# Position rows by an indicator matmul, normalisers stored once, w_out in pieces, z and w_down loaded during the up-projection

### What is the reference?

```python
xs = x_sample + _grid_posemb(T)          # row part: channels 0..1023, column part: channels 1024..2047
mod = silu(cond) @ w_ada + b_ada         # sh1, sc1, g1, sh2, sc2, g2
h = layernorm(x) * (1 + sc1) + sh1
q, k, v, o, gates, fr, ga, gb = split(h @ w_in)
hm, C, n, m = mlstm_bidir(...)           # 4 heads, chunks, forward and backward; C (256x256) and n (256) are outputs
hm = sigmoid(o) * head_norm(hm)
fr = real(fft2(fr))
mixed = sigmoid(ga) * (hm @ w_br_m) + sigmoid(gb) * (fr @ w_br_f)
x = layernorm(ALPHA * x + g1 * (mixed @ w_out))
u = (layernorm(x) * (1 + sc2) + sh2) @ w_up          # then a conv of width 3 over the tokens
x = layernorm(ALPHA * x + g2 * ((silu(gate) * val) @ w_down))
```

### What does the change do?

The row part of the position embedding is no longer broadcast by DMA. The 32 different rows are loaded three times, split into three bf16 parts (prow3, 96 partitions), and a matmul with a 0/1 matrix (rowind) puts the rows of a tile into PSUM; VectorE adds them to the tile, GpSimd adds the column part only. Statistics and transposes of the first tiles move to later blocks of w_ada; ScalarE takes all evictions of transposes and of q and k of head 0, and the order of the units of that stage is new. The normaliser n of each finished context state is copied into nst; one transpose and one store write all of them at the end of the heads. w_out is loaded in 16 pieces, one behind each w_br load. Three quarters of the first pair's z and a second quarter of w_down are loaded before the up-projection's tail, the last two quarters of w_down at its last matmul, and the first unit of the down-projection uses the other four PSUM banks.

```diff
     xn = [over("xn%d" % b, [128, D], BF16, wo_at + b * 4096) for b in range(2)]
-    prow = [over("prow%d" % b, [128, 1024], F32, (wo_at + 8192, late_at, late_at + 4096)[b]) for b in range(3)]
+    rowind = over("rowind", [96, 32, 64], BF16, wo_at + 8192)
+    prowf = over("prowf", [96, 1024], F32, late_at)
+    prow3 = over("prow3", [96, 1024], BF16, late_at + 4096)
...
     def sp_first(sp, hold):
         for c in range(2):
             sp.dma_start(out=condS[:, c, :], in_=cond[c].rearrange("(p k) -> p k", k=16)).then_inc(*L_cond.up(c, 16))
         sp.dma_start(out=badaR[:], in_=b_ada.rearrange("(j p) -> j p", p=128)).then_inc(*L_bada.up(0, 16))
+        for part in range(3):
+            sp.dma_start(out=prowf[part * 32:(part + 1) * 32, :],
+                         in_=posemb.rearrange("(r c) d -> r c d", c=64)[:, 0, 0:1024]).then_inc(*L_pr.up(part, 16))
         for i in range(NT):
-            b, p3 = i % 5, i % 3
+            b = i % 5
             if i == 5:
                 hold.wait_ge(*P.of(("ada", 13)))
             if i >= 5:
                 hold.wait_ge(*S.of(("xn", i - 5)))
             sp.dma_start(out=xt[b][:], in_=x_rows(i)).then_inc(*X[b].up(i, 16))
...
-            if i < 16:
-                if i >= 3:
-                    hold.wait_ge(*G.of(("xpos", i - 3)))
-                for r in range(2):
-                    sp.dma_start(out=prow[p3][r * 64:(r + 1) * 64, :],
-                                 in_=posemb[(2 * i + r) * 64, 0:1024].partition_broadcast(64)).then_inc(*PO[p3].up(i, 16))
...
+        g.memset(rowind[:], 0.0).then_inc(*G.up())
+        for part in range(3):
+            hold.wait_ge(*G.now())
+            g.affine_select(out=rowind[:], in_=rowind[:], pattern=[[-1, 32], [0, 64]], compare_op=ALU.not_equal, fill=1.0,
+                            base=-32 * part, channel_multiplier=1).then_inc(*G.up("rowind"))
+
+        def add_col(i):
             b = i % 5
             hold.wait_ge(*X[b].of(i))
-            hold.wait_ge(*PO[i % 3].of(i))
-            g.tensor_tensor(out=xt[b][:, 0:1024], in0=xt[b][:, 0:1024], in1=prow[i % 3][:], op=ALU.add).then_inc(*G.up())
             hold.wait_ge(*L_pc.of(0))
             g.tensor_tensor(out=xt[b][:, 1024:2048], in0=xt[b][:, 1024:2048], in1=pcol[:], op=ALU.add).then_inc(
-                *G.up(("xpos", i)))
+                *G.up(("xcol", i)))
...
     def t_evac(i, hb):
 
-        return V if (hb == 0 and i % 2 == 1) else S
+        return S
...
+    def row_bank(i):
+
+        return 2 if i < 6 else 4
+
+    def row_table(dve, hold):
+
+        hold.wait_ge(*L_pr.of(2))
+        dve.tensor_copy(out=prow3[:], in_=prowf[:]).then_inc(*V.up())
+        for part in (1, 2, 2):
+            sl = slice(part * 32, part * 32 + 32)
+            hold.wait_ge(*V.now())
+            dve.tensor_tensor(out=prowf[sl, :], in0=prowf[sl, :], in1=prow3[sl, :], op=ALU.subtract).then_inc(*V.up())
+            hold.wait_ge(*V.now())
+            dve.tensor_copy(out=prow3[sl, :], in_=prowf[sl, :]).then_inc(*V.up("prow3"))
+
     def dve_stat1(dve, hold, i):
         b, mv = i % 2, mv1[i % 4]
+        hold.wait_ge(*X[i % 5].of(i))
         if i < 16:
-            hold.wait_ge(*G.of(("xpos", i)))
-        else:
-            hold.wait_ge(*X[i % 5].of(i))
+            hold.wait_ge(*P.of(("row", i)))
+            for c2 in range(2):
+                xc = xt[i % 5][:, c2 * 512:(c2 + 1) * 512]
+                dve.tensor_tensor(out=xc, in0=xc, in1=PS[row_bank(i) + c2][:, :], op=ALU.add).then_inc(*V.up(("xrow", i)))
+            hold.wait_ge(*V.now())
         for c4 in range(4):
+            if c4 == 2 and i < 16:
+                hold.wait_ge(*G.of(("xcol", i)))
...
+        row_table(dve, hold)
...
-            if blk < 5:
-                dve_stat1(dve, hold, blk)
-            if 5 <= blk < 9:
-                ev_tr(dve, V, hold, blk - 5)
+            if 3 <= blk < 8:
+                dve_stat1(dve, hold, blk - 3)
...
+    def pe_row(pe, hold, i):
+        if i > 0:
+            hold.wait_ge(*V.of(("xrow", i - 1)))
+        else:
+            hold.wait_ge(*V.of("prow3"))
+            hold.wait_ge(*G.of("rowind"))
+        for c2 in range(2):
+            mm = pe.matmul(PS[row_bank(i) + c2][:, :],
+                           lhsT=rowind[:].rearrange("p a b -> p (a b)")[:, i * 128:(i + 1) * 128],
+                           rhs=prow3[:, c2 * 512:(c2 + 1) * 512], start=True, stop=True)
+        mm.then_inc(*P.up(("row", i)))
...
-            if 4 <= blk < 8:
-                pe_tr1(pe, hold, blk - 4)
+            if 4 <= blk < 8 or blk == 9:
+                pe_row(pe, hold, blk - 3 if blk < 8 else 5)
+            if 8 <= blk < 12:
+                pe_tr1(pe, hold, blk - 8)
...
             for tb in range(5):
-                for s in [("q", 0, tb), ("t", 0), ("t", 1), ("q", 1, tb), ("t", 2), ("t", 3), ("k", 0, tb), ("m", tb + 1),
-                          ("k", 1, tb)]:
-                    if s[0] == "t":
-                        if tb < 4:
-                            yield ("t", tb * 4 + 4 + s[1]), None, None
-                    elif s[0] == "m":
-                        if tb < 4:
-                            yield s, None, None
-                    else:
-                        yield s, n % 4, (V, S)[ev % 2]
-                        n, ev = n + 1, ev + 1
+                units = [("q", 0, tb), ("q", 1, tb), ("k", 0, tb), ("k", 1, tb)]
+                for x, s in enumerate(units):
+                    if x == len(units) - 1 and tb < 4:
+                        yield ("m", tb + 1), None, None
+                    yield s, n % 4, S
+                    n, ev = n + 1, ev + 1
+                    if tb == 4:
+                        continue
+                    i = tb * 4 + 4 + x
+                    if x == 3:
+                        continue
+                    for i in [i, i + 1] if x == 2 else [i]:
+                        if i + 2 < 16:
+                            yield ("row", i + 2), None, None
+                        yield ("t", i), None, None
...
-                                     in_=Cst[1][d][:, :, 0:256]).then_inc(*OC[d].up(None, 16))
-                        sp.dma_start(out=o_n[sq0 - 1, d, h].rearrange("(j p) -> p j", p=128), in_=Cst[1][d][:, :, 256],
-                                     allow_slow_non_contiguous=True).then_inc(*OC[d].up((h, sq0), 16))
+                                     in_=Cst[1][d][:, :, 0:256]).then_inc(*OC[d].up((h, sq0), 16))
                 fill(FILL[h * 40 + 2 * n + 1])
+        hold.wait_ge(*V.of("nrow"))
+        sp.dma_start(out=o_n.rearrange("s d h (j p) -> (s d h j) p", p=128), in_=nrow[:]).then_inc(*L_on.up(0, 16))
         hold.wait_ge(*V.of("gmrow"))
...
+                sq0, js = PAIRS[n]
+                if sq0 >= 1 and js == 1:
+                    hold.wait_ge(*V.of(("cst", h, n, 1)))
+                    for d in range(2):
+                        dve.tensor_copy(out=nst[:, sq0 - 1, d, h, :], in_=Cst[1][d][:, :, 256]).then_inc(
+                            *V.up(("nst", h, sq0)))
...
+        claim(7)
+        hold.wait_ge(*V.of(("nst", NH - 1, 2)))
+        pe.transpose(PS[7][0:32, 0:128], nst[:].rearrange("p s d h j -> p (s d h j)"), identf[:]).then_inc(*P.up("nT"))
+        taken[7] = (V, "nrow")
...
+        def load_wout(piece):
+            c8, kq = divmod(piece, 4)
+            g.dma_start(out=wout[:, c8, kq * 4:(kq + 1) * 4], in_=w_out[c8, :, kq * 4:(kq + 1) * 4]).then_inc(
+                *L_wout.up(c8 if kq == 3 else None, 16))
+
         load_br(0)
         load_br(1)
         fourier_over(hold)
-        for c8 in range(4):
-            g.dma_start(out=wout[:, c8], in_=w_out[c8]).then_inc(*L_wout.up(c8, 16))
+        load_wout(0)
         for cbk in range(2, 16):
             load_br(cbk)
+            load_wout(cbk - 1)
+            if cbk == 15:
+                load_wout(15)
...
+    def load_z0(sp, hold, jp):
+
+        hold.wait_ge(*ZO[0].of((10, 20, 32, 42)[jp]))
+        hold.wait_ge(*ZO[1].of((9, 21, 31, 43)[jp]))
+        if jp > 0:
+            hold.wait_ge(*P.of(("up", (NJ - 3, 1, 4) if jp == 1 else (NJ - 1, 0, 4))))
+        sp.dma_start(out=zb[0][jp][:], in_=z_d[0, :, jp * 11:(jp + 1) * 11, :]).then_inc(*ZI[0][jp].up(0, 16))
+
     def sp_up(sp, hold):
         x1_stored(hold)
         for j in range(NJ):
+            if j == 14:
+                load_z0(sp, hold, 0)
             if j == 38:
                 load_wd(sp, hold, 0, 0)
+            if j == NJ - 1:
+                load_z0(sp, hold, 1)
+                load_z0(sp, hold, 2)
+                hold.wait_ge(*P.of(("up", UP[-1])))
+                load_wd(sp, hold, 0, 1)
             hold.wait_ge(*V.of(("z", j)))
             sp.dma_start(out=z_d[:, :, j, :].rearrange("q p t -> p q t"),
...
-        load_z(0)
+        load_z0(sp, hold, 3)
+        up_over(hold)
...
+    def down_bank(u, ti, qq):
+        return ((u + 1) % 2) * 4 + ti * 2 + qq
...
                         hold.wait_ge(*V.of(("y", u - 2, ti)))
```

(49 more changed lines are left out.)

### Where does the old version spend its time?

The page is one execution under the profiler, slowest core; times in us unless marked ns, Lnnn a source line. Parts: engine busy times, 40 slices in busy tenths (PEclk is TensorE's granted clock), DMA queues, the critical chain, the costliest instruction groups (busy, mean ns, idle before and its releaser), DMA issues.

```text
span 4750.1 us, 65527 instructions; the slowest of 8 cores (4724.4 to 4750.1 us)
## 1 busy us (share of the span) xinstructions
PE 4415.7 (93%) x24651; PEld 2225.0 (47%) x24651; DVE 2164.8 (46%) x4314; ACT 1225.7 (26%) x2045; POOL 403.8 (9%) x378
## 2 busy tenths in 40 slices
PE   1489999999998997999989999999999998999998
PEld 1265465464564553444434444444444443444443
DVE  1543323323233324659865555555555552112544
ACT  1234224233233220006663222232222220000000
POOL 2400000000000000007510000000000000000000
PEclk9889999999999998999999999999999999999999
DMA  9825425426336226667733333332333326337552
GB/s 183 215 64 98 78 47 98 78 53 99 64 65 102 43 101 150 183 167 205 203 95 62 76 61 62 67 76 53 62 76 65 88 57 215 144 127 261 198 184 109
DMA packets 266551, 526.26 MB, mean 111 GB/s; under 512 B 66048, under 2 KB 191360, under 8 KB 242688
## 3 DMA queue, kind: packets, MB, share of 16 engines
q0 software_dynamic: 45840, 216.09, 24.4%
q1 hardware_dynamic: 170720, 265.87, 18.2%
q10 hardware_dynamic: 49680, 40.11, 3.1%
HBM read 573.91 MB, written 145.28 MB: 151 GB/s over the span
## 4 chain that ended last, share of the span: by engine, by line
PE 86%; DMA 9%; DVE 2%; ACT 1%; issue 1%; POOL 0%; another core or an unknown queue 0%; SPq 0%; ACTq 0%; DVEq 0%; POOLq 0%
PE ps L1974 32%; PE ps L2157 16%; PE ps L781 9%; PE ps L1619 5%; PE ps L816 5%; PE ps L1746 5%; PE ps L844 3%; PE ps L895 3%; PE ps L760 3%; DMA prow<-posemb 2%; DMA sg_d<-sgs 2%; DMA wad<-w_ada 2%; DMA wbuf<-w_ada 1%; PE ps L857 1%; DMA sgb<-sg_d 1%
## 5 line engine op out<-in xcount | busy, mean ns | idle before, releaser
L1974 PE MATMUL ps<-h2T_over,wu 128*128 128x512 bf16 x7040 | 1522.3, 379 | 8.2 <-DMA wu<-w_up 8.2
L1974 PEld LDWEIGHTS ps<-h2T_over,wu 128*128 128x128 bf16 x7040 | 689.3, 98 | 840.2 <-issue 11.7
L2157 PE MATMUL ps<-wd,zb 128*128 128x512 bf16 x3520 | 764.5, 380 | 19.3 <-DMA zb<-z_d 15.9
L1998 ACT ACTIVATE cbuf<-ps,cvT 128x512 f32<-128x512 f32 x440 | 342.8, 779 | 989.9 <-PE ps L1974 989.9
L781 PE MATMUL ps<-hT,wbuf 128*128 128x512 bf16 x2560 | 596.7, 387 | 0.9 <-ACT sgs L977 0.8
L2157 PEld LDWEIGHTS ps<-wd,zb 128*128 128x128 bf16 x3520 | 345.2, 98 | 438.6 <-issue 26.4
L2036 DVE SCALAR_TENSOR_TENSOR cbuf<-ps,cvT,cbuf 128x511 f32<-128x511 f32 x352 | 263.6, 749 | 466.0 <-ACT cbuf L1998 461.8
L781 PEld LDWEIGHTS ps<-hT,wbuf 128*128 128x128 bf16 x2560 | 248.6, 99 | 282.4 <-issue 26.1
L816 PE MATMUL ps<-hT,wbuf 128*128 128x512 bf16 x1280 | 296.6, 389 | 21.7 <-DVE hT L367 13.8
L1746 PE MATMUL ps<-wout,mxt_over 128*128 128x512 bf16 x1280 | 283.3, 380 | 0.9 <-DVE tm L1644 0.9
L2039 DVE SCALAR_TENSOR_TENSOR cbuf<-ps,cvT,cbuf 128x511 f32<-128x511 f32 x352 | 264.0, 750 | 37.4 <-DVE cbuf L2036 0.9
(11 more groups left out here) (234 smaller groups left out, 4007.0 us busy)
## 6 DMA issues: line engine op xcount, KB each, us to landing
zb<-z_d SPq DMA_DIRECT2D x80, 704.0 KB, 6.7
wu<-w_up POOLq DMA_DIRECT2D x44, 1024.0 KB, 9.0
wbuf<-w_in POOLq DMA_DIRECT2D x32, 1024.0 KB, 10.5
wad<-w_ada POOLq DMA_DIRECT2D x64, 512.0 KB, 6.0
z_d<-zs SPq DMA_DIRECT2D x44, 640.0 KB, 3.7
wdb_d<-w_down POOLq DMA_DIRECT2D x44, 512.0 KB, 11.0
sg_d<-sgs SPq DMA_DIRECT2D x160, 128.0 KB
x_d<-slot_over POOLq DMA_DIRECT2D x20, 1024.0 KB, 8.7
```

Of the source, the lines that this page charges most:

```text
L1974: mm = pe.matmul(PS[b][:, :], lhsT=wus[n % NWU][:, k, (j % 2) * 128:(j % 2 + 1) * 128], rhs=h2T[tb][:, k, :], start=(k == 0), stop=(k == K ...
L1998: act.activation(out=cb[:, part, tb * 512:(tb + 1) * 512], in_=PS[up_bank(s)][:, :], func=AF.Identity, bias=cvT[:, 3, blk:blk + 1], scale= ...
L2157: mm = pe.matmul(PS[bk][:, :], lhsT=zb[u % 2][jp][:, jl, ti * 128:(ti + 1) * 128], rhs=wd[jp][:, jl, qq * 512:(qq + 1) * 512], start=(jg = ...
```

### What were the times without the change?

| | |
|---|---|
| time, median of 3 runs | 4769.26 us (4763.12 to 5062.45) |
| the profiled execution | 4751.66 us, span 4750.1 us on core 7 |
| PE busy | 4415.7 us (93%) |
| DVE, ACT, POOL busy | 2164.8, 1225.7, 403.8 us |
| first stage: last matmul for w_ada, and end of q and k of head 0 | starts at 145.98 us, about 303.35 us |
| granted TensorE clock, 150 to 200, 200 to 250, 250 to 300 us | 0.84, 0.75, 0.90 |
| PE busy in the same three stretches of 50 us | 26.69, 34.27, 40.84 us |
| merge: PE busy from 1820 to 1840 and 1840 to 1860 us, clock | 0.22 and 4.90 us of 20, 0.56 and 0.67 |
| w_out loads (4 of 2 MB), issued at 1802.1 to 1803.7 us | 20.2, 38.3, 54.4 us to landing (least, median, most) |
| matmuls of the up-projection | 7040 in 1522.3 us busy |
| end of the up-projection's matmuls | 3948.2 us |
| the kernel after the changed places | the down-projection, to 4750.1 us |

### What was predicted before the run?

The prediction took TensorE, 93% busy, to set the end, and summed 33 + 12 + 36 + 1 = 82 us off 4769, or 4687. It predicted 4688 us, 4660 to 4725 with 8 chances in 10.

### Did it help?

Run time went down by 3.4%.

The changed kernel takes 4606.25 us (median), against 4763.12 and 4769.26 us before; the ratio is 0.9663, with a 95% interval of 0.9635 to 0.9692.

What follows compares the result with a forecast made beforehand.

Steps and rivals of the forecast that it cites:

- the three places with a large term: Merge, end of the up-projection and first stage: nearly all of TensorE's idle time was said to lie where the change acts.
- The normaliser stores are off the path: minus 1.: Stores of the normalisers: claimed to be off the path, so changing them saves only 1 us.
- The merge, minus 33: Merge: TensorE's 35.3 us of waits for the gated sums nearly vanish with w_out in half-megabyte pieces, saving 33 us.
- a gate load behind 8 MB of w_out: Merge: the gated sums wait for sgb, read back while 8 MB of w_out are in flight; 35.3 us lost.
- The end of the up-projection, minus 12: End of the up-projection: loads of z and w_down leave about 13 us earlier, saving 12 us.
- the data of w_down stay the bound: After the up-projection: 8.4 MB still need some 27 us, the first unit's own matmuls only four times 9.5 us.
- the 27.15 us: End of the up-projection, before the change: taken as the time w_down's last quarter is on the way, from 3962.
- The first stage, minus 36: First stage: fewer broadcasts, halved GpSimd adds and shorter TensorE waits save 36 us in all, 8 and 28.
- forecast 8: First stage: two broadcasts that came before w_ada had landed go away, saving 8 us.
- GpSimd's build of the 0/1 matrix: First stage, feared: w_ada starts late behind this build; with stalled tiles the stage loses 100 us, kernel 4780 us.
- forecast 28: First stage: q and k of head 0 end about 30 us sooner than by the same start, counted as minus 28.
- The round trip of each tile: First stage, feared: TensorE, VectorE, ScalarE, TensorE in strict order stalls the q and k matmuls by 8 us a tile.

### Why was the prediction wrong?

The prediction summed four terms to 82 us: merge 33, end of the up-projection 12, first stage 36, normaliser stores 1. Measured are about 160. The prediction also held nearly all of TensorE's idle time to lie in the three places with a large term. Of the 334 us that TensorE was idle before, 64 lay in none of them but in the heads, the stretch from the first v matmul of head 0 to the first matmul of the Fourier projection.

**The step that failed: "The normaliser stores are off the path: minus 1."** The waits name no engine that stood for one of these 16 stores, and they were counted as free. But each of them writes 256 numbers of 4 bytes, one by one, into DRAM, and with them some of the other transfers land late: the latest block of w_ada in the heads takes 16.5 us to land, 7.9 after the change and 29.7 with every store issued twice, at medians of 6.0, 5.7 and 6.3. With the normaliser part of the change alone the kernel took 0.979 of its former time, about 100 us less; with every store issued twice it took 1.022 of it. These 4-byte stores are the main cause of the measured outcome: some 100 of the 160 us.

Shown of it: it is the pieces and not the store (as many stores of one 1 KB piece each: 0.979), not the queue they stand in (issued by ScalarE: 1.000), and only pieces that go to DRAM (the same pieces into SBUF: 0.983).

The way it reaches TensorE is read from the waits, and no run isolates it: in the heads, blocks of w_ada and the stores of the gates (sg_d) land late; ScalarE has two buffers for the gates and stands (121.1 us before, 67.6 after), so its scaling of V comes late, and TensorE waited 26.4 us for the w_ada blocks and 23.1 us for the scaled V. Its granted clock was lower as well where it paused more (0.98 over the heads before, 0.93 with the stores twice, 1.00 with the change). Why a 4-byte write into DRAM holds up the others stays open.

In the profiled executions the heads went from 1242.2 to 1169.0 us on the slowest core, 73 and not 100 less; the profiled execution of before was the shortest of its kernel (4752 us; others took up to 4813), while without these stores the kernels agreed within a few microseconds (4685 to 4688, and 4605 to 4607 with the whole change). Small stores that nobody waits for had to be judged by what lands late beside them, and both waits stood in the list of before.

**The merge, minus 33: right.** It took 315.7 us before and 281.0 after, 34.7 less; the wait of 35.3 us for the gated sums is 3.4 us. The mechanism, a gate load behind 8 MB of w_out, is borne out by the trace: in the merge's first 100 us the latest load of sgb took 51.6 us to land before and 17.0 after. That it would land in a few microseconds is not: the median went up, from 4.7 to 8.0 us, but TensorE hardly waits for it. The merge was not isolated by a run of its own.

**The end of the up-projection, minus 12: right.** From the last matmul of the up-projection to the end it is 802.3 us before and 788.5 after, 13.8 less. That the data of w_down stay the bound came true: TensorE starts on the first quarter at once (3816.1 us, right behind the last matmul of the up-projection) and then waits 8.1 us for the next. This second quarter is not loaded before the tail of the up-projection, as the description of the change has it, but asked for at its last matmul (3816.9 us). One row was misread: the 27.15 us that were taken for the last quarter of w_down before are the third's; the last took 35.3 us, and TensorE did not wait for it.

**The first stage, minus 36: right in kind, a little too large.** w_ada ended 11.6 us earlier (forecast 8). Its loads did start late behind GpSimd's build of the 0/1 matrix, as the prediction feared (10.7 us instead of 2.0), and w_ada still ended sooner. q and k of head 0 then took 22.0 us less (forecast 28), and the gates' step after them, which had no term, 3.8 us more, with a granted clock of 0.76 from 250 to 300 us. Together 29.8. The round trip of each tile did not stall: the transposes wait 15.3 us for ScalarE where it was 19.4, and no longer for VectorE (15.7). The waits for modulated blocks went from 13.8 to 11.5 us, and 8.5 of those stand ahead of the first block. The 22.0 us are partly the choice of core: q and k took 156.4 us on the core shown before and 147 to 152 on the other seven, against 131 to 135 on the eight after.

**Not in the sum:** the stage with w_out took 5.6 us more on the cores shown (310.2 and 315.8). Over all eight cores it is 309 to 318 us before and 311 to 316 after, so no loss is shown.

The other three terms were 81 us in the forecast; by the stages of the cores shown they are 78.3 (29.8 + 34.7 + 13.8), or 72.7 with the 5.6 of the stage with w_out. The changed kernel with only the piecewise stores put back took 4696 and 4703 us, some 70 less than before on the same chip, and near the forecast of 4687: what missed was, in the main, the one term.

### What carries over to other kernels?

A store that nobody waits for is not free when it is cut into small pieces: look in the list of transfers for small ones with long landings (1 KB in 13.7 us here) and in the waits for loads and stores that land late around them, and price it by those. A long landing by itself proves nothing: the loads of sn (the normalisers that each head starts from), also 1 KB in 4-byte pieces, take 10.6 us before and 11.7 after. One run in which the store is of one piece settles it. Gather such columns in SBUF, turn them with one transpose and write rows once; 32 rows of 512 bytes replaced 4096 pieces of 4 bytes here. When many short waits in a steady stage have the same two or three releasers, ask for their common cause before calling the stage bound by TensorE.

### What did the runs show of the hardware that was not expected?

Sixteen stores of 1 KB in 4-byte pieces to DRAM, per core, cost the kernel about 100 us, some 6 us each, and sixteen more another 104 (0.0218 of some 4780), though the DMA engines' mean busy share in the heads was only 0.44. The same pieces into SBUF cost nothing that can be seen (0.983 of the time before, and 0.979 without them). With the stores twice, the DMA engines were busy for 0.50 of the heads and moved 70 GB/s, where it had been 0.44 and 78, and 0.42 and 83 with the change.

The harm may not stay on the core that stores. On the core shown of the kernel before, a wait of TensorE of 5.29 us for a w_ada block ended at 430.19 us, before this core issued its first piecewise store at 432.38; the seven others had issued theirs between 413.3 and 424.7 us, each by its own start. Cores' starts are not aligned in these traces and no run stored from some cores only, so that the cores disturb each other through the memory is a guess that was not tested.
